# Idle products of ones and identity on TensorE ahead of its waits at stage ends, norms and routing, in a two-block transformer kernel

## The edit

`Kit.warm(e, n)` takes the next PSUM bank in turn, waits until it is free, and runs n products of the 128x128 ones and the 128x128 identity into it; nobody reads them, and the bank is given back with no semaphore. With `kept` the products go into 128 unread columns of a bank that is in use. The calls stand in TensorE's program only, ahead of its waits; their counts are written in the diff. No other engine's program changes.

```diff
--- before.py
+++ after.py
@@ -347,7 +347,7 @@
 
     def __init__(self, nc, dram, outer):
         self.nc, self.dram, self.outer = nc, dram, outer
-        self.flags, self.counters = [], []
+        self.flags, self.counters, self.warmed = [], [], 0
         CL, ncst = const_layout()
         VL, nvec = vec_layout()
         self.CL, self.VL, self.ncst = CL, VL, ncst
@@ -377,6 +377,21 @@
     def sb(self, st, name, shape, dtype=F32):
         return st.enter_context(self.nc.sbuf_tensor(name, shape, dtype))
 
+    def warm(self, e, n, kept=None):
+
+        if kept is not None:
+            for _ in range(n):
+                e.matmul(kept, self.C("ones"), self.C("ident"), False, False)
+            return
+        self.warmed += 1
+        key = ("warm", self.warmed)
+        ps = self.banks.take(key)
+        for tok in self.banks.free(key):
+            e.wait_ge(*tok)
+        for _ in range(n):
+            e.matmul(ps[:, 0:P], self.C("ones"), self.C("ident"), True, True)
+        self.banks.done(key)
+
     def root_table(self, e, f=ACT.Abs_reciprocal_sqrt):
 
         if self.root.n:
@@ -393,6 +408,7 @@
 
     def again(self):
 
+        self.warmed = 0
         for f in self.flags:
             f.n = 0
         self.banks.again()
@@ -1024,6 +1040,7 @@
     def __init__(self, g, S, key, ada, Y, c0, c1, gain, j, w, sums, after):
         self.g, self.S, self.key, self.ada, self.Y, self.c0, self.c1 = g, S, key, ada, Y, c0, c1
         self.gain, self.j, self.w, self.after = gain, j, w, after
+        self.warms = (0, 0)
         self.own = sums is None
         self.sums = Sums(g, S, (key, "own"), c1 - c0, at=c0) if sums is None else sums
 
@@ -1035,10 +1052,14 @@
 
     def pe(self, e):
         if self.own:
+            self.g.warm(e, self.warms[0])
             for k in range(KT):
                 self.sums.add_pe(e, k)
+        if not self.own:
+            self.g.warm(e, self.warms[0])
         self.sums.total_pe(e)
         if self.after is not None:
+            self.g.warm(e, self.warms[1])
             for k in range(KT):
                 self.after.add_pe(e, k)
 
@@ -1973,9 +1994,11 @@
         pre.parts = (self.glu.hh, self.glu.hl)
         self.glu.pre, self.glu.first = pre, first
         self.post = Post(g, S, "post", ada, self.Y, c0, c1, gain, j, 0.5, sums, after)
+        self.warms = 0
 
     def pe(self, e):
         self.pre.pe(e)
+        self.g.warm(e, self.warms)
         self.glu.pe(e)
         self.ada.need(e, "pe", self.sets)
         self.post.pe(e)
@@ -2089,6 +2112,7 @@
 
     def pe(self, e):
         g, p, S, ada = self.g, self.S.pe, self.S, self.ada
+        g.warm(e, 22)
         self.q.pe(e, [], 2, self.pre.each)
         self.k.pe(e, [])
         self.v.pe(e, [])
@@ -2098,6 +2122,7 @@
         self.att.pe(e, self.rope.ready() + self.v.ready(), self.hgrn.early_pe)
         self.SA.pe.note("end")
         self.hgrn.pe(e, self.level_pe, self.state_pe)
+        g.warm(e, 9)
         self.norm.pe(e)
         for name, src, tok in (("oa", self.OA, self.att.ready()[0]), ("oh", self.OH, S.dve.at("oh"))):
             for f in range(KT):
@@ -3152,6 +3177,7 @@
 
     def pe(self, e):
         self.pre.pe(e)
+        self.g.warm(e, 15)
         self.mla.pe(e, self.rwkv)
         self.rwkv.pe(e, self.attended_pe, self.amid_pe)
         self.led_pe(e)
@@ -3486,6 +3513,7 @@
             for k in range(KT):
                 ins = e.matmul(ps[0:16, lo - self.c0:hi - self.c0], self.router.RW[:, s, k, :], g.X[:, k, lo:hi], k == 0, k == KT - 1)
         ins.then_inc(*p.up("logits"))
+        g.warm(e, (6, 11)[self.l])
         self.rows_pe(e, 0)
         ps = g.banks.take((name, "scores"))
         for tok in g.banks.free((name, "scores")):
@@ -3494,7 +3522,11 @@
         for tb in range(nb):
             ins = e.transpose(ps[:, 16 * tb:16 * tb + 16], self.tmp[0:16, tb * P:(tb + 1) * P], g.C("ident")[0:16, 0:16])
         ins.then_inc(*p.up("scores"))
+        if self.l == 0:
+            g.warm(e, 7)
         self.rows_pe(e, 1)
+        if self.l == 1:
+            g.warm(e, 9)
         self.count_pe(e)
         got = []
         for what in ("gate", "up"):
@@ -3544,6 +3578,7 @@
     def lead_pe(self, e, k):
 
         if k == 2:
+            self.g.warm(e, (10, 7)[self.l])
             self.owner_pe(e)
         return self.pre.each(k)
 
@@ -3670,6 +3705,8 @@
             ins.then_inc(*p.up(("shared", f)))
             ws.settle((self.name, "shared", f), p.now())
         ws.end()
+        if self.l == 1:
+            g.warm(e, 18, got[KT - 1][:, 256:256 + P])
         for tb in range(nb):
             e.wait_ge(*S.dve.at(("sum", tb)))
             for f in range(KT):
@@ -4071,6 +4108,9 @@
             self.ffn2 = Ffn(g, st, "f2", ada, Pre(g, N, "p2", ada, 256, T, gain("norm_pre", 16), 6, 7, s_f2), 256, T, "ffn2_w_in",
                             "ffn2_w_out", gain("norm_post", 16), 8, (3, 1), s_ab, 20)
             self.ffn2.glu.aside = self.pre_ctx
+        self.ffn1.warms, self.ffn1.post.warms = 17, (12, 23)
+        self.mixer1.post.warms = (9, 15)
+        self.ffn2.warms, self.ffn2.post.warms = 21, (9, 16)
         blk1.close()
         blk2 = ExitStack()
         router = Router(g, blk2, ada)
```

## What the kernel has to compute

```python
def ada_pre(z, g, shift, scale):
    return rmsnorm(z, g) * (1 + scale) + shift

def ada_post(z, y, g, gate, w):
    return z + w * gate * rmsnorm(y, g)

def swiglu(h, w_in, w_out):
    gate, up = jnp.split(h @ w_in, 2, axis=-1)
    return (jax.nn.silu(gate) * up) @ w_out

def moe_ffn(h, prm):
    t = h.reshape(B * L, D)
    scores = jax.nn.sigmoid((t @ prm['router_w']).astype(jnp.float32))
    ...
    g = jnp.einsum('td,edf->tef', t, prm['w_gate'])
    u = jnp.einsum('td,edf->tef', t, prm['w_up'])
    y = jnp.einsum('tef,efd->td', jax.nn.silu(g) * u * combine[..., None], prm['w_down'])
    y = y + (jax.nn.silu(t @ prm['sh_gate']) * (t @ prm['sh_up'])) @ prm['sh_down']
```

## Baseline

| | before |
|---|---|
| median of 3 runs | 2501.73 us (2499.76 to 2503.27) |
| profiled execution | 2503.71 us, span 2501.9 us |
| TensorE busy | 2294.3 us (92%) |
| VectorE busy | 1773.9 us (71%) |
| ScalarE busy | 1054.5 us (42%) |
| mean granted clock of TensorE | 0.962 |
| chain that ended last | PE 40%, DVE 11%, DMA 8%, ACT 4% |

### Profiler output for the unedited kernel

One profiled execution on the slowest core, in us unless ns is written; L12 is line 12 of the kernel. 1 busy time (PEld: TensorE's weight loads), 2 busy tenths in 40 slices (PEclk: granted clock), 3 DMA queues, 4 the chain that ended last, 5 costly groups with the idle time before them and its releaser, 6 DMA issues.

```text
span 2501.9 us, 38518 instructions
## 1 busy us (share of the span) xinstructions
PE 2294.3 (92%) x14854; PEld 1692.6 (68%) x14854; DVE 1773.9 (71%) x3451; ACT 1054.5 (42%) x2069; POOL 339.2 (14%) x534
## 2 busy tenths in 40 slices
PE   6899999799989799989999899999899998998996
PEld 3678777454887689934454577775667775667775
DVE  5976786687747687824758677775688875748995
ACT  4222222233221434413134344442477773446884
POOL 0111110100000011000200233330112210002220
PEclk9999999899999899989998999999899999998998
DMA  8566663242326478712111000001389982126995
GB/s 333 203 210 210 202 210 135 105 143 76 118 68 222 146 263 272 242 42 67 42 42 35 18 3 3 3 2 35 115 309 345 333 297 106 51 82 214 343 337 193
DMA packets 114919, 386.46 MB, mean 154 GB/s; under 512 B 20144, under 2 KB 22320, under 8 KB 114480
## 3 DMA queue, kind: packets, MB, share of 16 engines
q1 hardware_dynamic: 76496, 275.81, 31.5%
q0 software_dynamic: 34848, 95.47, 11.5%
q10 hardware_dynamic: 3392, 12.72, 1.3%
HBM read 389.16 MB, written 26.21 MB: 166 GB/s over the span
## 4 chain that ended last, share of the span: by engine, by line
PE 40%; DVE 11%; DMA 8%; ACT 4%; issue 3%; POOL 1%; DVEq 0%; ACTq 0%; SPq 0%; POOLq 0%
PE ps L144 37%; DMA RG<-in_w 6%; DVE moe0wl L156 2%; PE ps L147 2%; DVE moe1wl L156 2%; DMA AR<-in_a 1%; DVE f2wl L156 1%; ACT moe0wh L153 1%; DVE acc L164 1%; DVE H L164 1%; ACT moe1wh L153 1%; DMA moe0back<-moe_outs 0%; DVE X L164 0%; POOL rwWU L156 0%; ACT H L153 0%
## 5 line engine op out<-in xcount | busy, mean ns | idle before, releaser
L144 PE MATMUL ps<-H,RG 128*128 128x256 f32 (+2 forms) x1088 | 357.2, 489 | 14.0 <-ACT H L153 14.0
L164 DVE SCALAR_TENSOR_TENSOR acc<-AR,cs,acc 128x512 f32<-128x512 f32 x420 | 295.3, 746 | 39.1 <-DMA AR<-in_a 36.9
L144 PEld LDWEIGHTS ps<-H,RG 128*128 128x128 f32 (+1 forms) x1088 | 204.7, 193 | 149.8 <-issue 132.6
L156 DVE TENSOR_TENSOR moe0wl<-RG,moe0wh 128x1024 fp32r<-128x1024 f32 x144 | 173.6, 1219 | 41.2 <-ACT moe0wh L153 36.4
L153 ACT ACTIVATE moe0wh<-RG 128x1024 fp32r<-128x1024 f32 x144 | 150.9, 1061 | 73.0 <-DMA RG<-in_w 43.1
L203 POOL DMA_DIRECT2D AR<-in_a x152 | 81.6, 537 | 682.9 <-DVE acc L164 584.8
L156 DVE TENSOR_TENSOR moe1wl<-RG,moe1wh 128x1024 fp32r<-128x1024 f32 x120 | 144.4, 1219 | 21.9 <-ACT moe1wh L153 19.1
L153 ACT ACTIVATE f1wh<-RG 128x1024 fp32r<-128x1024 f32 x66 | 69.8, 1062 | 203.2 <-PE ps L144 203.2
L144 PE MATMUL ps<-f1hh,f1wh 128*128 128x512 f32 x352 | 140.9, 400 | 4.6 <-DVE f1hl L156 4.6
L153 ACT ACTIVATE moe1wh<-RG 128x1024 fp32r<-128x1024 f32 x120 | 126.0, 1060 | 45.3 <-DMA RG<-in_w 29.0
L144 PE MATMUL ps<-f1hl,f1wh 128*128 128x512 f32 x352 | 138.9, 395 | 0.0
(11 more groups left out here) (637 smaller groups left out, 5686.0 us busy)
## 6 DMA issues: line engine op xcount, KB each, us to landing
RG<-in_w SPq DMA_DIRECT2D x524, 512.0 KB, 4.9
AR<-in_a POOLq DMA_DIRECT2D x152, 512.0 KB, 3.8
moe0back<-moe_outs ACTq DMA_DIRECT2D x4, 1024.0 KB, 8.0
CT<-in_consts ACTq DMA_DIRECT2D x1, 2546.0 KB, 14.1
X<-in_x ACTq DMA_DIRECT2D x1, 2048.0 KB, 11.7
moe_rows<-moe0ht POOLq DMA_DIRECT2D x4, 512.0 KB, 5.3
moe1back<-moe_outs ACTq DMA_DIRECT2D x2, 1024.0 KB, 5.9
X<-in_ctx ACTq DMA_DIRECT2D x1, 1024.0 KB, 5.7
```

What stands on the lines that cost most here:

```text
L144: return Silent() if self.e is None else self.e.matmul(out, lhs, rhs, start=start, stop=stop, skip_group_check=True)
L156: return Silent() if self.e is None else self.e.tensor_tensor(out, a, b, op)
L164: return Silent() if self.e is None else self.e.scalar_tensor_tensor(out=out, in0=a, scalar=s, in1=b, op0=op0, op1=op1)
```

## Forecast, written ahead of the run

The prediction saw TensorE filling 92% of the span and 40% of the chain that ended last, slowed by a low clock after waits. Gains at about 21 places sum to 18.5 us, less 3 for weight waits: 2486 us, 2476 to 2497.

## Measured

New time over old: 0.9945, so faster.

The changed kernel took 2487.81 us (median of 4 runs, 2485.67 to 2491.08) against 2500.74 us of the kernel before beside it (4 runs, 2499.48 to 2503.27): a ratio of 0.9945, 95% interval 0.9932 to 0.9958. The ratios here are worked out from the single runs and differ a little from the quotient of the medians, which is 0.9948. It is faster by 12.9 us, inside the range that was forecast (2476 to 2497) and 1.8 us from the predicted time.

A forecast was written before the change was run, and what follows sets the result against it.

The forecast's parts named there:

- some 4 us of work until it is back: After TensorE's waits at stage ends, norms and routing: granted clock 0.50 (1.2 GHz) for some four microseconds of work.
- five and seven products: First two 3 us stretches after a wait: five and seven products of 512 columns at clock 0.50, eight in the third.
- Nothing real is pushed back: In waits of 3.68 us (mixer) and 2.38 us (sums of squares): idle products end about when the wait does.
- The forecast's way to the other side: Products outlast 1.6 to 2.4 us waits or their banks hold TensorE: 21 places, 1 us each, about 2510 us; slower: 0.05.
- The sums of squares at the end of the first mixer: Sixteen records of 256 columns took 5.38 us against 3.55 at full clock: 1.8 us to come back.
- The 25 records of 512 columns at the start of the second block's first mixer: The 25 records after a wait at the mixer: about 1.7 us to come back.
- Five mixer and norm places: Five of about 21 places, at mixers and norms: 1 to 2 us each, about 8 us together.
- Two routings: Routing in each of two layers, where the clock stays at 0.50: 2.5 us lost each, about 5 us together.
- Last turns of the experts and final sums: The two last expert turns 1.5 us each and the final sums 1.5 us: about 4.5 us.
- The deduction of 3 us for waits on weights: In the expert stretches: some of the 18.5 us gain goes into waits for weights, say 3 us.

## Looking back

### Why the prediction was right

**The cause.** The kernel became 12.9 us faster because 286 idle products keep TensorE busy in waits behind which its clock used to be at 0.50 (1.2 GHz). With the same PSUM banks taken and no product run, the kernel was where it had been: a ratio of 0.9997 (0.998 to 1.0014), mean granted clock 0.963, against 0.9945 and 0.980 with the products. Products in the expert layers alone gave 0.995 (0.9931 to 0.9969), products everywhere else alone 0.9962 (0.9938 to 0.9985), and every count halved 0.9939 and 0.9944, so they act wherever they stand. At the start of the second block's first mixer the records of 512 columns in successive 3 us went from five and seven, at 0.50 and 0.86, to nine and nine at 1.00.

On the clock the prediction used only what the rows showed, low behind a wait and some 4 us of work until it is back. At that mixer it was nearer 5: the records began at 1078.90 us and the clock was back at 1083.8 us. What the forecast called five and seven products there are records, of which a float32 product has two. By the Trainium skill, page "TensorE: Matmul & The Clock Gate", section "Part 1: The HAM clock gate", the low level is the default state and activity releases the throttle. The trace agrees: with no other work added than products that nobody reads, the clock stood at 1.00 over this stretch.

**Nothing real is pushed back: right at nearly all places.** The forecast took it that the idle products end about when the wait does. A product was put at 0.22 us and measured 0.23 (fifteen took 3.51 us). Nine of them left 0.38 us of a wait of 2.38 us; fifteen filled one of 3.68 us. The forecast's way to the other side was products that outlast the waits, at 21 places 1 us each (idle products stand at 23). Its 2510 us for this doesn't add up, as 21 us on 2501.7 us make 2523 us. In the changed kernel's first profile it occurred clearly at the very first place alone, and by 0.4 us ahead of the owner products in the first expert layer's routing, whose operand VectorE had ready at 1781.53 us and which began at 1782.02 us. At the first place TensorE came from products of two columns, the clock was down when the idle products began, and they were paid at 1.2 GHz. The changed kernel's timeline and clock at the start of the first feed-forward layer:

```profile
36.56 6.76 PE L144 MATMUL ps<-CT 128*128 128x128 f32 x34
43.07 0.48 PE L144 MATMUL ps<-f1hh,f1wh 128*128 128x512 f32 x1
...
36.00:39.00 3.00, 3.00 (x15) 3.00 (x15) 2.08 (x6) 0.91 (x2) 0.00 (x0) 0.50 1.09 454
39.00:42.00 3.00, 3.00 (x16) 3.00 (x15) 3.00 (x6) 2.65 (x5) 0.00 (x0) 0.50 0.98 411
42.00:45.00 3.00, 3.00 (x19) 2.66 (x18) 3.00 (x8) 2.82 (x7) 0.00 (x0) 0.96 0.98 412
```

Seventeen products took 6.76 us, 0.40 us each, in a wait of 4.20 us. The first real product began at 43.07 us, where it had begun at 40.43 us; 0.5 us of this the kernel had been behind already, the other 2.2 us are the products'. It then ran at full clock, and the 2.2 us were made up: VectorE was 0.5 us behind the kernel before at 37 us and still at 67 us, so the place came out at about zero.

**The terms at the places: right in sum, off in parts.** What a place gave is how much further VectorE's instructions run ahead of the kernel before behind it than ahead of it. The forecast had 18.5 us, and nine places sum to 19.1 us in one profile of the changed kernel and 15.7 us in another.
- The sums of squares at the end of the first mixer: 1.8 us forecast, 1.68 and 1.69 measured.
- The 25 records of 512 columns at the start of the second block's first mixer: about 1.7 us forecast, 2.62 measured in both profiles. The rows from which it was read begin at 1080 us, 1.1 us after the records did, and so leave out part of the loss; half of the 4.9 us at the low clock is 2.5 us.
- Five mixer and norm places, 1 to 2 us each and about 8 together: 6.9 us measured (2.62, 1.68, 1.67, 0.50, 0.45), the last two below the 1 us. A sixth, the start of the first mixer, isn't among the nine. TensorE's first 64 records there took 14.05 us instead of 15.44, and between 450 and 515 us VectorE's lead rose by 0.7 us in one profile of the changed kernel and 0.85 in the other, while it fell by 1.4 us with the banks taken and no product run.
- Two routings, about 5 us: 6.6 us in one profile and 3.5 in the other. They are the least steady term.
- Last turns of the experts and final sums, about 4.5 us: 5.6 and 5.3 us, which takes in the expert outputs' way back.

**The deduction of 3 us for waits on weights: right that something is given back, too narrow in where.** The forecast took it that 3 us of the gain would go into waits for weights in the expert layers. Over the weight streams of the two expert layers the changed kernel lost 1.4 and 2.3 us of lead in one profile; in the other it won 1.3 and lost 1.1 us. But it also lost lead at places that have no idle products, because the clock fell there instead. The first turn of layer 1's experts lost 1.6 us in all six profiles of kernels with products, and nothing in the kernel that took the banks alone. In the kernel before and then in the changed one, the stretch around the same wait of 2.00 us for the expert's activations:

```profile
2290.00:2293.00 3.00, 2.46 (x16) 2.15 (x17) 1.96 (x4) 0.91 (x2) 0.00 (x0) 1.00 0.89 273
2293.00:2296.00 3.00, 3.00 (x16) 2.50 (x15) 2.34 (x3) 2.57 (x4) 1.74 (x1) 1.00 0.89 311
```

```profile
2277.00:2280.00 3.00, 2.58 (x9) 1.96 (x10) 1.83 (x4) 0.38 (x1) 0.00 (x0) 0.67 0.84 255
2280.00:2283.00 3.00, 3.00 (x16) 2.74 (x15) 1.51 (x2) 2.06 (x3) 0.51 (x1) 0.77 0.81 292
```

The wait is the same to the hundredth, and so are TensorE's instructions in the 9 us before it; it came 13 us earlier, and the clock behind it went from 1.00 to 0.67. The like happened at the end of the delta-rule scan, where neither kernel has an idle product near. First the kernel before, then the changed one:

```profile
1717.49 1.08 PE L144 MATMUL ps<-absg,RG 128*128 128x512 f32 x2
...
1719.81 1.12 PE L144 MATMUL ps<-rwk,CT 128*128 128x512 f32 x2 [0.65 <-DVE rwk L156]
1720.77 2.74 PE L144 MATMUL ps<-abr,RG 128*128 128x512 f32 x6
```

```profile
1711.10 1.74 PE L144 MATMUL ps<-absg,RG 128*128 128x512 f32 x2
...
1714.29 2.07 PE L144 MATMUL ps<-rwk,CT 128*128 128x512 f32 x2 [0.39 <-DVE rwk L156]
1716.15 3.76 PE L144 MATMUL ps<-abr,RG 128*128 128x512 f32 x6
```

In the scan steps ahead of this the two timelines agree to 0.01 us; then the clock was at 0.56 and 0.50 over 6 us, the products of 512 columns took up to twice as long (2.07 us against 1.12), and 2.8 us of lead were gone. In the changed kernel's second profile 1.1 us went there, and in one of the two profiles with halved counts none. By the Trainium skill, page "TensorE: Matmul & The Clock Gate", section "Part 1: The HAM clock gate", the clock's monitor runs free of the kernel, so that the point of a change depends on when the work lands. The traces agree in that the same kernel, with halved counts, had 0.58 behind an idle time of 2.49 us in one execution and 1.00 behind the same in another. So a marginal stretch can lose the clock in one execution and keep it in the next; that a free-running monitor is the reason rests on the page.

**How near the number came is partly luck.** The forecast was 1.8 us off, while the parts of the span outside the nine places wandered by -6.5 to +5.3 us between single profiles, the two routings alone gave 6.6 us once and 3.5 us once, and terms that were too small and too large made up for each other.

**What stays open.** Because of this wandering, how much of the loss outside the places belongs to the change isn't settled. Nor is the exact gap between full and half counts, which was 1.9 us with overlapping intervals.

### What to carry to other kernels

Where TensorE waits some microseconds for other engines and then sets the pace itself, look at the granted clock behind the wait: if it is at 0.50, products that nobody reads, put ahead of the wait, give back what its first 4 to 5 us of work lose, here 1.7 to 2.6 us for the start of a mixer that TensorE paces and less elsewhere. Price a filler product from a row at the clock that the place has (0.23 us at full clock, 0.40 at half here) and stop short of the wait's end, since half of the products did nearly as well here (ratios of 0.9939 and 0.9944) and those that outlast the wait push the real work back, by 2.2 us at one place. Judge the sum over several executions and compare place by place, since moving the work also moves where the clock falls elsewhere.

### What the runs showed of the hardware that was not expected

- Idle time alone doesn't decide. At the starts of mixers the clock was at 1.00 behind 1.92 us idle and at 0.50 behind 3.71 us; behind 2.49 us it was at 0.58 in one execution and at 1.00 in another of the same kernel. An idle time of 2.00 us before an expert's turn left it at 1.00 in the kernel before and at 0.67 in the changed one.
- The clock also falls with little idle time, in runs of small products: at the end of the scan it fell after idle times of 0.86 and 0.36 us in the changed kernel, and behind the same idle times it stayed at 1.00 in the kernel before.
- With every count of idle products halved, one routing gave -0.12 us in one execution and 4.06 us in another.
- 45.4 us more of TensorE's busy time came with a shorter kernel, so its busy share (92%, then 94%) said nothing of the gain; the mean granted clock (0.962, then 0.980) did.
